# Two semaphore presets of a two-layer encoder moved from the first work of POOL into the body of its attention stages

**Trace summary.** The page is one execution under the profiler, slowest core; times in us unless marked ns, Lnnn a source line. Parts: engine busy times, 40 slices in busy tenths (PEclk is TensorE's granted clock), DMA queues, the critical chain, the costliest instruction groups (busy, mean ns, idle before and its releaser), DMA issues. The chain is left out here.

```text
span 2945.6 us, 39988 instructions
## 1 busy us (share of the span) xinstructions
PE 2738.3 (93%) x15338; PEld 2207.9 (75%) x15338; DVE 1540.7 (52%) x1903; ACT 1144.4 (39%) x1900; POOL 1221.3 (41%) x1122
## 2 busy tenths in 40 slices
PE   8989999999879999999899999899998899999995
PEld 5868777777768779777667778777776777897874
DVE  4147536776456443475241665377754764235733
ACT  3124424666345414431121343266654453244111
POOL 1464325443245450256325633444332554305650
PEclk9999999999989999999999999999999999999997
DMA  5252223231344556753234332423213564567432
GB/s 195 93 143 94 84 83 116 88 99 65 129 147 161 186 159 161 247 165 122 87 132 121 117 100 72 124 87 99 81 58 122 179 196 151 164 186 240 137 108 84
DMA packets 398039, 381.56 MB, mean 130 GB/s; under 512 B 92177, under 2 KB 336529, under 8 KB 397841
## 3 DMA queue, kind: packets, MB, share of 16 engines
q1 hardware_dynamic: 358864, 296.92, 33.6%
q10 hardware_dynamic: 38976, 82.00, 7.5%
HBM read 248.75 MB, written 130.09 MB: 129 GB/s over the span
## 5 line engine op out<-in xcount | busy, mean ns | idle before, releaser
L266 PE MATMUL pair<-h_hi,w_hi 128*128 128x512 f32 x1792 | 744.2, 415 | 110.1 <-ACT ev L281 56.1
L266 PE MATMUL pair<-h_hi,w_lo 128*128 128x512 f32 x1792 | 713.4, 398 | 0.0
L266 PE MATMUL pair<-h_lo,w_hi 128*128 128x512 f32 x1792 | 713.0, 398 | 0.0
L246 POOL TENSOR_TENSOR w_hi<-w_stage,masks 128x256 fp32r<-128x256 f32 x312 | 257.3, 856 | 681.9 <-PE pair L266 613.0
L266 PEld LDWEIGHTS pair<-h_hi,w_hi 128*128 128x128 f32 x1792 | 345.4, 193 | 237.3 <-issue 87.3
L266 PEld LDWEIGHTS pair<-h_hi,w_lo 128*128 128x128 f32 x1792 | 344.5, 192 | 76.5
L266 PEld LDWEIGHTS pair<-h_lo,w_hi 128*128 128x128 f32 x1792 | 345.9, 193 | 71.4 <-issue 5.3
L281 ACT ACTIVATE ev<-pair 128x512 f32<-128x512 f32 x224 | 132.6, 592 | 400.8 <-PE pair L266 399.8
L251 POOL TENSOR_TENSOR w_lo<-w_stage,w_hi 128x256 fp32r<-128x256 f32 x312 | 247.8, 826 | 6.1
L1447 ACT ACTIVATE diff_p<-pair,diff_stat 128x1024 f32<-128x1024 f32 x128 | 143.1, 1118 | 127.4 <-DVE diff_stat L1550 123.4
L1693 POOL TENSOR_TENSOR w_lo<-w_stage,w_hi 128x256 fp32r<-128x256 f32 x128 | 138.1, 1110 | 109.2 <-ACT w_hi L1805 109.2
(11 more groups left out here) (297 smaller groups left out, 5123.6 us busy)
## 6 DMA issues: line engine op xcount, KB each, us to landing
w_stage<-in_w_in SPq DMA_DIRECT2D x134, 512.0 KB, 4.2
proj<-ev ACTq DMA_DIRECT2D x132, 512.0 KB, 2.7
gate<-proj SPq DMA_DIRECT2D x48, 512.0 KB, 3.7
prep_x<-proj SPq DMA_DIRECT2D x24, 512.0 KB, 5.3
resid<-xT SPq DMA_DIRECT2D x16, 512.0 KB, 6.3
diff_vx<-proj SPq DMA_DIRECT2D x16, 512.0 KB, 3.3
prep_g<-gc_rows SPq DMA_DIRECT2D x16, 512.0 KB, 5.6
qd_t<-prep_eg SPq DMA_DIRECT2D x16, 512.0 KB, 2.6
```

The costliest lines, as they stand in the source:

```text
L246: last = nc.gpsimd.tensor_tensor(w_hi[s][:, part], w_stage[s][:, part], bcast(ones, PIECE), ALU.mult)
L266: last = nc.tensor.matmul(bank(self.banks[half]), a[s][:, c, :], b[:, c, w], start=(c == 0 and n == 0), stop=(c == KC - 1 and n == 2))
```

**Timings so far.**

| | before |
|---|---|
| time, median of 3 | 2941.32 us (2940.42 to 2941.53) |
| the profiled execution: its time, its span | 2948.06 us, 2945.6 us |
| busy share of the span: PE, PEld, DVE, POOL, ACT | 93%, 75%, 52%, 41%, 39% |
| granted TensorE clock, mean | 0.971 |
| POOL w_hi L246 idle, waiting for PE pair L266 | 613.0 us |

**Task.**

```python
for l in range(DEPTH):                                   # DEPTH = 2
    proj = jnp.einsum('bsd,de->bse', rmsnorm(x, norm_g[l]), w_in[l])
    o_a = windowed_gqa(a_q, a_k, a_v, a_sink[l], cos, sin)      # both rotate q and k first:
    o_b = diff_attention(b_q, b_k, b_v, lam, ...)               # [t1*c - t2*s, t2*c + t1*s]
    o_c = rmsnorm(o_fwd + o_bwd, c_norm_g[l])                   # gated delta rule, both directions
    merged = gates[0] * y_a + gates[1] * y_b + gates[2] * y_c
    x = x + merged @ w_out[l]
return rmsnorm(x, final_g)
```

**Modification.** The two attention stages no longer preset the next stage on entry. In "win" the 48 semaphore instructions stand behind POOL's fifth split, in "diff" the 40 stand behind its third. The clear of the other set stays at the beginning of the stage.

```diff
@@ attend_window
-            with Phase("win") as (block, q):
+            with Phase("win", preset=False) as (block, q):
@@ its POOL program
                     sine(3)
                     split(4)
                     split(5)
+                    set_signals("diff")
                     sine(4)
                     split(6)
@@ attend_full
-            with Phase("diff", tables + 3 * P * 4) as (block, q):
+            with Phase("diff", tables + 3 * P * 4, preset=False) as (block, q):
@@ its POOL program
                         sine(0, n, XR0[n])
                     split(2)
                     split(3)
+                    set_signals("prep")
                     sine(1, 0)
                     split(4)
```

**Predicted.** TensorE was taken to bound both attention stages, except at their start, where it waits for ScalarE's copies. 2 x (3.2 + 0.3) = 7 us, of which 6.3 kept, gave 2935.0 us, range 2931.5 to 2939.5.

**After the run.** The edit hardly moved the run time (-0.18%).

Twenty runs of each kernel: the changed one took 2937.39 us in the median, the one before 2942.37 us. The ratio is 0.9982, with a 95% interval of 0.9974 to 0.9991: 5.3 us less (0.0018 x 2942.37; 2.6 to 7.6 by the interval). The profiled execution of the changed kernel took 2942.03 us, with a span of 2939.8 us and a mean granted clock of 0.973 (before 2945.6 us and 0.971). One of the twenty runs of the changed kernel took 6899.77 us at full clock; no trace shows why, and the ratio leaves it out.

A forecast was written before the change was run, and what follows sets the result against it.

The forecast's parts named there:

- The likelier side, faster by over 0.2%: Whole kernel: a time under 2935.4 us, chance 0.53; within 0.2% had 0.45, slower by over 0.2% had 0.02.
- What the presets cost in front: POOL's start in both attention stages: at most 0.10 us per semaphore instruction, 4.3 us saved in "win", 3.5 in "diff".
- The windowed stage gains nothing, as its sines wait for loads: Start of "win": the gain is lost because the second sine waits for its data; 0.3 us a layer allowed.
- The first sine of the differential stage starts 3.8 us sooner and runs 1 us longer, which leaves 2.8 us: POOL, start of "diff": sine 3.8 us earlier, slowed about 1 us beside VectorE's cosine, leaving 2.8 us for what follows.
- 1.8 us of TensorE's wait for the copy go: TensorE, start of "diff": of the 2.61 us wait for ScalarE's second side copy, some 1.8 us go.
- The third side half keeps its clock, 1.5 us: TensorE in "diff", the 24 matmuls behind that wait: near full clock with a short wait, about 1.5 us shorter.
- 3.2 us at the first scores, in each layer: TensorE in "diff": the scores behind the third side half come 3.2 us earlier, once per layer.
- Later waits may take some back, 0.7 us: Behind the stage starts: later waits may take some gain back, so 6.3 us kept of 7.
- Put back in mid stage, the presets cost nothing: Both attention stages: presets behind a split in mid stage cost nothing, as POOL there waits for TensorE.
- The way to a slower time, a weight load sent sooner into the loads of the sines: Third weight load about 4 us sooner: "win" starts 3 us later per layer, "diff" gains only 1.5; 2944.3 us.

**Why the prediction was right.**

The main cause: in the differential attention POOL's first work began 3.1 us sooner, and that shortened all the ways by which TensorE depends on it at the stage's start. There TensorE first makes three side halves, 24 matmuls each of the input projection, and then the first scores. The third half waits for ScalarE's copy of the second, which stands behind ScalarE's split of the queries; the scores wait for the split keys; and the softmax waits for VectorE's row maxima, which stand behind all of that. Queries and keys both start with POOL's sine. With only that half of the change the kernel took 0.9977 of the time (0.9965 to 0.9988); with only the half in the windowed attention 0.9995 (0.9986 to 1.0004). The forecast was 2935.0 us, 6.3 less than before; measured were 5.3 less (2.6 to 7.6), at 2937.39 us inside the range of 2931.5 to 2939.5. The likelier side, faster by over 0.2%, had 0.53; the measured 0.18% fell to the other, with 0.45. The way to the gain was as said, but that the total came this near is in part luck: the 0.6 us of the windowed stage did not come, and a second gain in the differential stage, up to 1.6 us a layer, was not foreseen.

- **What the presets cost in front.** Said: at most 0.10 us each, 4.3 us in the windowed stage and 3.5 in the differential one. Measured, by POOL's first start counted from TensorE's first matmul of the stage: 4.34 to 0.31 us for 48, and 3.39 to 0.31 for 40, so 0.08 us each, 4.0 and 3.1 us. The bound of 0.10 took the whole idle time for them, with the 0.3 us and the clear that stay, and the 3.5 us were 0.4 too many.
- **The windowed stage gains nothing, as its sines wait for loads.** Said with 0.3 us allowed a layer. Its length was 276.82 and 277.22 us for 277.11 and 276.94, and POOL's 4 us ended in DMA waits of 2.83, 2.01 and 1.04 us in layer 0, where one of 1.41 us had been. In two of six such stages over all runs, in none of eight with the presets in front, the stage was 2 us shorter by a side half that kept its clock; whether that was chance is open, and the time with this half alone (0.9986 to 1.0004) would allow 2 us.
- **The first sine of the differential stage starts 3.8 us sooner and runs 1 us longer, which leaves 2.8 us.** Measured: 4.05 us sooner, and 3.79 us long for 2.83, as VectorE's cosine now runs beside it; that left 3.1 us. The Trainium skill, page "SBUF — State Buffer", section "Who interferes with whom", says that a VectorE instruction with two SBUF inputs contends with a GpSimd instruction that reads SBUF; the trace agrees, with those 0.96 us.
- **1.8 us of TensorE's wait for the copy go.** Measured: 2.61 to 0.78 us, 1.83, in both layers.
- **The third side half keeps its clock, 1.5 us.** Measured: 7.26 to 5.65 us, a grant of 0.77 to 1.00. That the wait brought the fall is shown by ten filler matmuls put into it in the old kernel: the half then ran at 1.00. The Trainium skill, page "TensorE: Matmul & The Clock Gate", section "HAM oscillation — how this bites in real kernels", describes such a case, in which a wait for data sends the clock down and the next tile starts at the low level. The trace agrees, with two matmuls at full clock between its wait of 2.61 us and the fall.
- **3.2 us at the first scores, in each layer.** Measured from the stage's start: 3.43 us in layer 1 and 2.26 in layer 0, where the first side half ran 1.2 us longer at the low clock. It takes POOL's earlier start: with the clock kept by filler alone the scores came 0.8 to 0.9 us sooner, with the copy put ahead of the queries in ScalarE's order, and POOL as late as before, 0.2 us, as the keys' sine, sum and split then held them back (a wait of 3.22 us). Those start on POOL too.
- **Not foreseen: a second low stretch.** Some 44 us into the stage TensorE waits 1.70 us in both kernels. The old one ran low behind it in both layers (a grant of 0.75 in layer 0), the new one at 1.00, worth 1.6 us a layer (4.45 us for 2.88 to the next transposes in layer 0). With it the stage gained 3.85 and 4.28 us, 8.1 in all, where the forecast had 6.4 for this stage. It is no sure part of the change: with the half in the differential attention alone the stretch was low again in one layer, and that stage gained 3.3 us, about the 3.2 of the forecast; in one layer of the old order, with only the windowed half moved, it was missing. Why it comes and goes is open.
- **Later waits may take some back, 0.7 us.** In layer 1 they did, by 0.7 us: VectorE's first row maxima began only 2.73 us sooner (2.56 in layer 0), TensorE waited 0.84 us for ScalarE's exponentials ahead of the scores of the third of 32 steps, and of the lead of 3.43 us 2.73 were left there. In layer 0 the lead went from 2.26 to 2.44 us. After the second stretch it was constant, 3.9 and 4.3 us, to the last of the 32 steps. This loss is not what lies between 8.1 and 5.3 us. Over the four traced stages with POOL's early start (the whole change, and its differential half alone) the mean length is 341.0 us, over four of the old order 344.5: 3.45 us a layer, 6.9 in all, inside the interval of 2.6 to 7.6. The other stages differ from trace to trace, with no sign of a cost: outside the two attentions they took 1701.8 us before, 1704.1 after, 1702.0 with the differential half alone and 1697.0 with the filler. What part the median keeps is known only as far as the interval.
- **Put back in mid stage, the presets cost nothing.** Right, but the reason given, that POOL waits for TensorE there, was not it. In the windowed stage the 48 stand ahead of a wait of 13.83 us for a load. In the differential stage of the changed kernel the 40 instructions stand between a split and a sine that follow each other without a gap: see the last section.
- **The way to a slower time, a weight load sent sooner into the loads of the sines.** Not seen in the stage's length. The second sine started 14.69 and 15.20 us into the windowed stage, before 15.22 and 14.22: 1.0 us later in layer 1, within the spread that the old kernel's two layers have.

**What to carry to other kernels.**

At the head of a stage, follow each wait of the busiest engine back by all its ways before removing work from another engine: here one engine's late start fed the copy, the keys and the row maxima, and repairing one way alone (344.4 us for 344.9) only moved the wait. Where the same earlier start ends in a wait for a load, it is worth nothing (the windowed stage). A bookkeeping prefix need not go whole: with half of it left in front, TensorE's wait for the copy stayed at 0.78 us and three quarters of the stage's gain stayed. The longest of the ways, VectorE's row maxima, passed the rest on.

**What the runs showed of the hardware.**

Forty semaphore instructions cost POOL 3.1 us in front of a stage and no time at all behind four tensor instructions that were under way. Timeline of POOL in the changed kernel, layer 0; the presets stand between the second and the third row:

```profile
464.79 3.72 POOL L246 TENSOR_TENSOR w_hi<-w_stage,masks 128x256 fp32r<-128x256 f32 x4 [5.36 <-PE pair L266]
468.59 3.82 POOL L251 TENSOR_TENSOR w_lo<-w_stage,w_hi 128x256 fp32r<-128x256 f32 x4
472.37 1.73 POOL L1257 TENSOR_TENSOR diff_xr<-diff_xr,sin 128x256 f32<-128x256 f32 x1
```

The sine's start, 472.37 us, is where the split ends (468.59 + 3.82 = 472.41). The old kernel, without them there, looks the same: 471.81 + 3.81 and 475.57. The likely reading is that they were run while the four instructions were still being worked off; no run varied how much work stood ahead of them.

The clock did not fall behind every wait of one length. Behind the 1.70 us wait some 44 us into the differential stage the grant was low in both layers of the old kernel and in neither of the changed one; over all traces it was low in 5 of 14 such stages (4.4 us to the next transposes) and not in the other 9 (2.9 us), and both kinds occur with POOL early and with POOL late. In one stage the third side half kept full clock behind a wait of 1.70 us, and in three it fell behind 2.61 to 2.70. Over the execution such stretches of one or two us come and go, and they are the size of the effect studied here: the same stage start needed 7.96 us in one trace and 9.15 in another.
